# Hybrid decoder block on 8 cores: projection and middle stage joined in one program, gate products moved among the middle's steps in plain float32

### What does this kernel compute?

```python
ada = silu(c) @ w_ada + b_ada                      # shift, scale, gate, for both halves
u = rmsnorm(x, g_mix) * (1 + sc1) + sh1
z = u @ w_in      # qm, km, vm, om (512 each), i, f (4 each), q_lat 256, kv_lat 128, kr 32, gate_m, gate_a (1024 each)
qm, km = split(silu(causal_conv(concat(qm, km), conv_w, conv_b)))
hm = mlstm_chunkwise(qm / sqrt(128), km, vm, i, log_sigmoid(f))
hm = sigmoid(om) * (rms(hm) * g_mhead)             # 4 heads of 128
y_m = hm @ w_branch_m
cq, ckv = rmsnorm(q_lat, g_q_lat), rmsnorm(kv_lat, g_kv_lat)
oa = mla_attention(...)                            # 8 heads, queries cq @ w_uq, keys and values ckv @ w_ukv, rope
y_a = oa @ w_branch_a
y = sigmoid(gate_m) * y_m + sigmoid(gate_a) * y_a
h = x + gt1 * (y @ w_out)
u2 = rmsnorm(h, g_ffn) * (1 + sc2) + sh2
h = h + gt2 * ((silu(u2 @ w_g) * (u2 @ w_up)) @ w_ffn_out)
out = rmsnorm(h, g_final)
```

### What does the change do?

Project and mix become one program. A table fixes the buffer of each panel: all weights, w_ada pieces included, run through eight buffers (four, and then twelve, later). The query, query-latent, output-gate and branch-gate panels are multiplied unsplit, as plain float32 with a float32 copy of the core's own columns of u (one instruction stream per product where there were three). Query products move ahead of the values. The four gate column blocks are placed between the steps of mix; their sigmoids move to the tail. Fourteen of the 48 w_ada pieces are loaded after the numerators, and four are multiplied in the tail. Gains g_q and g_kv are applied in ScalarE evacuations. In front, c is loaded as one row and spread by a matmul; x is transposed raw, and the rms factor, spread by a matmul, is applied in the evacuation. The numerators move ahead of the heads' loop.

```diff
+LOAD_X = ada(0, 2)
+LOAD_KEYS = (P_KM, *ada(2, 4), P_KM + 1, *ada(6, 4), P_KM + 2, *ada(10, 4), P_KM + 3, *ada(14, 2))
+LOAD_VALUES = (*run(P_LV, 3), *ada(16, 2), P_V, *run(P_QM, 4), *run(P_QL, 2), *ada(18, 4), P_V + 1, P_V + 2, *ada(22, 3), P_V + 3, *ada(25, 3),
+               *run(P_OM, 4), *run(P_G, 4))
+LOAD_GATES = (*run(P_G + 4, 4), *ada(28, 2), *run(P_G + 8, 4), *ada(30, 2))
+LOAD_LAST_GATES = (*run(P_G + 12, 4), *ada(32, 2), *run(P_BM, 2))
+LOAD_BRANCH = (*ada(34, 2), P_BM + 2, *ada(36, 2), P_BM + 3, *ada(38, 6), *run(P_BA, 4))
+LOAD_TAIL = (*ada(44, 4), *run(P_OUT, NPANEL - P_OUT))
+LOADS = ((run(0, RAW + XP), LOAD_X + LOAD_KEYS + LOAD_VALUES + LOAD_GATES), (run(0, RAW), LOAD_LAST_GATES),
+         (run(0, RAW) + run(RAW + XP, XRAW), LOAD_BRANCH + LOAD_TAIL))
...
+def ada_dot(dve, m, i):
+
+    w = raw(m, NPANEL + i)
+    landed(dve, m, NPANEL + i)
+    dve.scalar_tensor_tensor(out=w, in0=w, scalar=1.0, in1=m.csil[:, :], op0=ALU.mult, op1=ALU.mult,
+                             accum_out=m.ada[:, i:i + 1]).then_inc(m.ada_done, 1)
...
+def whole_columns(pe, m, x, bank, n, k0, kn_, n0, start, stop):
+
+    landed(pe, m, n)
+    w = kn(raw(m, n), kn_)
+    for k in range(kn_):
+        mm = pe.matmul(banks(m, bank, n0), x[:, k0 + k, :], w[:, k, :], start=start and k == 0, stop=stop and k == kn_ - 1)
+    mm.then_inc(m.raw_used, 1)
...
             pe.wait_ge(const_landed, 16)
...
             def turn(t):
-                pe.wait_ge(x_normed, t + 1)
+                pe.wait_ge(x_landed[t // 2], 16)
                 if t >= 3:
-                    pe.wait_ge(*((xt_dve, t - 2) if t < 7 else (xt_act, 1)))
+                    pe.wait_ge(xt_scaled, t - 2)
...
+            pe.wait_ge(late_ready, 1)
+            for first in range(2):
+                for j in range(4):
+                    landed(pe, m, P_QM + j)
+                    w = kn(raw(m, P_QM + j), 2)
+                    for t in (first, first + 2):
...
+                            mm = pe.matmul(banks(m, t // 2)[:, t % 2 * HALO:(t % 2 + 1) * HALO], w[:, k, t * P:(t + 1) * P], u_late[:, 2 * j + k, :],
+                                           start=j + k == 0, stop=j == 3 and k == 1)
...
-            for i in range(4):
-                if i >= 2:
-                    pe.wait_ge(q_drained, i - 1)
-                for j in range(4):
-                    own_columns((6 + i) % 8, P_G + 4 * i + j, 2 * j, 2, BANK, j == 0, j == 3)
...
+        def on_sync(sp):
+            sp.wait_ge(m.w_used, P_QM)
             sp.dma_start(wuq[:, :, :], io.w_uq.rearrange("(k p) n -> p k n", p=P)).then_inc(w_landed, 16)
...
+            for n in LOAD_GATES + LOAD_LAST_GATES:
+                load(sp, m, n)
+            sp.wait_ge(num_done, 1)
+            for n in LOAD_BRANCH:
+                load(sp, m, n)
...
+            def gates(i, js):
+
+                if js[0] == 0:
+                    pe.wait_ge(*((g_drained, i) if i else (m.v_drained, 7)))
+                    pe.wait_ge(m.own_ready, 1)
+                for j in js:
+                    whole_columns(pe, m, m.uown, 1, P_G + 4 * i + j, 2 * j, 2, BANK, j == 0, j == 3)
...
+            gates(0, range(4))
...
             scores_t(0)
             pe.wait_ge(w_landed, 64)
...
             mm.then_inc(qup_done, 1)
+            scores_t(1)
+            gates(1, range(2))
...
             scores_t(2)
-            scores_t(3)
+            gates(1, range(2, 4))
...
+            gates(2, range(2))
+            scores_t(4)
+            gates(2, range(2, 4))
...
+            gates(3, range(2))
+            scores_t(6)
+            gates(3, range(2, 3))
+            scores_t(7)
+            gates(3, range(3, 4))
...
             scores(0)
             scores(1)
-            pe.wait_ge(qabs_split, 2)
-            scores_t(6)
-            scores_t(7)
+            numerators()
             for h in range(AH):
-                if h == 4:
-                    numerators()
                 turn(h)
...
+                if h < 6:
+                    dots(32 + 2 * h, 2)
+                if h in (3, 4, 5, 6):
+                    split_lo(dve, m, P_BM + h - 3)
...
+            for half in range(2):
+                act.activation(m.gsig[:, half * D:(half + 1) * D], m.gsig[:, half * D:(half + 1) * D], ACT.Sigmoid).then_inc(gsig_ready, 1)
             for n in range(P_BM + SLOTS, P_OUT + 4):
                 split_hi(act, m, n)
...
-            dve.wait_ge(m.w_used, P_BM + 4)
+            for i in range(44, 48):
+                ada_dot(dve, m, i)
+            dve.wait_ge(m.ada_done, 6 * KT)
+            c = COLS["b_gt2"][0]
+            dve.tensor_tensor(m.gcol[:, KT:2 * KT], m.ada[:, 5 * KT:6 * KT], m.cols[:, c:c + KT], ALU.add).then_inc(gcol_ready, 1)
+            dve.wait_ge(gsig_ready, 2)
+            dve.wait_ge(m.w_used, nth(P_BM + 4))
             own.then(dve.tensor_tensor(ym[:, :], banks(m, 2, D), m.gsig[:, 0:D], ALU.mult))
```

More of the change, by code:

```diff
@@ L52, with run, ada, places @@
 LVW, LVK, VW = LW + MD, 3, (MH - 1) * MD
[L53 to L59, removed]
+RAW, XP, XRAW, SLOTS = 4, 4, 8, 4
+NADA = 6 * KT
+def run(first, n):
+    return tuple(range(first, first + n))
+def ada(first, n):
+    return run(NPANEL + first, n)
+LOAD_X = ada(0, 2)
[8 more added lines that the diff above has]
+         (run(0, RAW) + run(RAW + XP, XRAW), LOAD_BRANCH + LOAD_TAIL))
+def places():
+    where, last, turns, position = {}, {}, {}, 0
+    for slots, loads in LOADS:
+        for n in loads:
+            slot = min(slots, key=lambda i: last[i][0] if i in last else -1)
+            where[n] = (slot, turns.get(slot, 0), last[slot][1] if slot in last else None)
+            last[slot] = (position, n)
+            turns[slot] = turns.get(slot, 0) + 1
+            position += 1
+    return where
 COLS = {}
 for _name, _n in (("b_sh1", KT), ("b_sh2", KT), ("b_sc1", KT), ("b_sc2", KT), ("b_gt1", KT), ("b_gt2", KT), ("g_mix", KT), ("g_ffn", KT),
-                  ("conv_w", CONV * 2 * MH), ("conv_b", 2 * MH)):
+                  ("conv_w", CONV * 2 * MH), ("conv_b", 2 * MH), ("g_kv", 1), ("g_q", QR // P)):
     COLS[_name] = (sum(n for _, n in COLS.values()), _n)
 NCOLS = sum(n for _, n in COLS.values())
-R_MH, R_Q, R_KV, R_BG = 0, MW, MW + QR, MW + QR + KVR
+R_MH, R_BG = 0, MW
 NROWS = R_BG + 2 * MH
@@ L76 @@
 NCONST = K_QVALID + HALO
+VORDER = (3, 4, 5, 6, 7, 0, 1, 2)
+WHERE = places()
 SCALE = AQK ** -0.5
@@ L137, in width @@
     return LVK * LVW if P_LV <= n < P_V else 2 * VW if P_V <= n < P_QM else PW
[L140 to L146, removed]
-def raw(m, n):
[L150 to L158, removed]
+def raw(m, n):
+    slot, w = WHERE[n][0], width(n)
+    return m.raw[:, slot, 0:w] if slot < RAW else m.xp[:, slot - RAW, 0:w] if slot < RAW + XP else m.xraw[:, slot - RAW - XP, 0:w]
@@ new lines, in landed, with whole, nth, load @@
+def landed(eng, m, n):
+    slot, turn, _ = WHERE[n]
+    eng.wait_ge(m.raw_landed[slot], 16 * (turn + 1))
+def whole(n):
+    return P_QM <= n < P_BM
+def nth(n):
+    return n if n < P_QM else n - (P_BM - P_QM)
+def load(sp, m, n):
+    slot, _, last = WHERE[n]
+    if last is not None:
+        if whole(last):
+            sp.wait_ge(m.raw_used, last - P_QM + 1)
+        elif last >= NPANEL:
+            sp.wait_ge(m.ada_done, last - NPANEL + 1)
+        else:
+            sp.wait_ge(m.w_lo, nth(last) + 1)
+    src = m.io.w_ada[n - NPANEL] if n >= NPANEL else m.io.panels[n, :, 0:width(n)]
+    sp.dma_start(raw(m, n), src).then_inc(m.raw_landed[slot], 16)
@@ L168, in split_lo @@
 def split_lo(dve, m, n):
[L169 to L172, removed]
+    dve.wait_ge(m.w_hi, nth(n) + 1)
+    if nth(n) >= SLOTS:
+        dve.wait_ge(m.w_used, nth(n) - SLOTS + 1)
+    dve.tensor_tensor(m.wlo[:, nth(n) % SLOTS, 0:width(n)], raw(m, n), m.whi[:, nth(n) % SLOTS, 0:width(n)],
                       ALU.subtract).then_inc(m.w_lo, 1)
@@ L244, in ada_pair @@
[L244 to L255, removed]
+        def on_sync(sp):
+            sp.dma_start(csil[0:1, :], io.c).then_inc(c_landed, 16)
+            sp.dma_start(m.ident, io.const[:, K_ID:K_ID + P]).then_inc(const_landed, 16)
@@ L275, in _, with on_pool @@
-        @block.gpsimd
-        def _(pool):
+            for n in LOAD_VALUES:
+                load(sp, m, n)
+        def on_pool(pool):
             own = Count(pool, m.pool_own)
@@ L502, in low @@
                     split_lo(dve, m, p)
-            affine(0)
-            low(P_KM, 1)
+            for t in range(NC - 2):
+                scaled(t)
+                if t == 3:
+                    dve.wait_ge(c_ready, 1)
+                    dots(0, 2)
+                    dve.wait_ge(b_ready, 1)
+                    affine(0)
+            low(P_KM, 1)
+            scaled(NC - 2)
+            scaled(NC - 1)
+            dve.wait_ge(aff_ready, 2)
+            dve.wait_ge(xt_scaled, NC)
+            dve.wait_ge(sq_done, NC)
+            step(dve.tensor_scalar(kn(temp[:, 0, :], NC), xs[:, :, 0:P], aff[:, 0:1], aff[:, KT:KT + 1], ALU.mult, ALU.add))
```

(217 more changed lines are left out.)

519 lines of the change are left out of this document (218 added, 301 removed).

### What does the profiler show before the change?

How to read it: one execution, slowest core, us unless ns; L and a number is a source line. 1 busy time by engine, 2 the same in 40 slices (tenths; PEclk the granted TensorE clock), 3 DMA queues, 4 the chain that set the end, 5 groups by cost and what they waited for, 6 DMA issues and landing times. The chain is left out here.

```text
span 424.7 us, 5200 instructions; the slowest of 8 cores (420.3 to 424.7 us)
## 1 busy us (share of the span) xinstructions
PE 364.3 (86%) x1870; PEld 308.0 (73%) x1870; DVE 304.6 (72%) x446; ACT 250.1 (59%) x369; POOL 36.7 (9%) x46
## 2 busy tenths in 40 slices
PE   0564999999999998777769999897949999999993
PEld 0463888899999995555567798785827888887872
DVE  1398889586987999665664334348389999998885
ACT  2665556446644435759596834255466988887761
POOL 0178000000300001000003500000000000000000
PEclk9996999999999999999878999988897999999997
DMA  7987999904599998787200009389854899999951
GB/s 196 335 295 251 253 322 313 310 15 148 197 304 338 317 319 253 246 274 216 88 2 0 2 0 265 132 191 342 260 198 149 264 320 339 341 320 327 336 180 49
DMA packets 26572, 95.64 MB, mean 225 GB/s; under 512 B 2801, under 2 KB 2801, under 8 KB 26546
## 3 DMA queue, kind: packets, MB, share of 16 engines
q1 hardware_dynamic: 26546, 95.31, 70.4%
HBM read 94.77 MB, written 0.52 MB: 224 GB/s over the span
## 5 line engine op out<-in xcount | busy, mean ns | idle before, releaser
L165 ACT ACTIVATE whi<-raw 128x1024 fp32r<-128x1024 f32 (+2 forms) x65 | 66.8, 1039 | 54.9 <-DMA raw<-in_panels 32.9
L172 DVE TENSOR_TENSOR wlo<-raw,whi 128x1024 fp32r<-128x1024 f32 (+2 forms) x65 | 77.2, 1200 | 23.6 <-ACT whi L165 22.9
L172 DVE TENSOR_TENSOR wlo<-xraw,whi 128x1024 fp32r<-128x1024 f32 x54 | 64.9, 1222 | 10.4 <-ACT whi L165 9.2
L165 ACT ACTIVATE whi<-xraw 128x1024 fp32r<-128x1024 f32 x54 | 56.4, 1059 | 18.0 <-PE ps L189 13.9
L187 PE MATMUL ps<-whi,uhi 128*128 128x296 f32 (+3 forms) x176 | 59.9, 340 | 8.0 <-DVE wlo L172 8.0
L188 PE MATMUL ps<-wlo,uhi 128*128 128x296 f32 (+3 forms) x176 | 58.9, 335 | 0.0
L189 PE MATMUL ps<-whi,ulo 128*128 128x296 f32 (+3 forms) x176 | 58.8, 334 | 0.0
L187 PEld LDWEIGHTS ps<-whi,uhi 128*128 128x128 f32 x176 | 33.1, 188 | 13.9 <-DVE wlo L172 8.3
L187 PE MATMUL ps<-uhi,whi 128*128 128x512 f32 (+1 forms) x96 | 34.9, 364 | 7.0 <-DVE ulo L498 7.0
L249 DVE SCALAR_TENSOR_TENSOR ada_raw<-ada_raw,csil 128x1024 f32<-128x1024 f32 x32 | 38.7, 1249 | 1.7 <-DMA ada_raw<-in_w_ada 1.7
L187 PE MATMUL ps<-whi,u2hi 128*128 128x512 f32 x88 | 36.9, 419 | 0.8 <-DVE u2lo L1270 0.8
(11 more groups left out here) (258 smaller groups left out, 686.4 us busy)
## 6 DMA issues: line engine op xcount, KB each, us to landing
raw<-in_panels SPq DMA_DIRECT2D x58, 512.0 KB, 7.8
xraw<-in_panels SPq DMA_DIRECT2D x54, 512.0 KB, 11.5
ada_raw<-in_w_ada SPq DMA_DIRECT2D x16, 1024.0 KB, 8.3
gsig<-in_w_ada SPq DMA_DIRECT2D x8, 1024.0 KB, 8.7
arena<-in_x SPq DMA_DIRECT2D x4, 1024.0 KB, 11.9
raw<-in_panels SPq DMA_DIRECT2D x4, 384.0 KB, 7.7
raw<-in_panels SPq DMA_DIRECT2D x3, 444.0 KB, 11.1
wuq<-in_w_uq SPq DMA_DIRECT2D x1, 768.0 KB
```

What stands on the lines that cost most here:

```text
L165: act.activation(m.whi[:, n % SLOTS, 0:width(n)], raw(m, n), ACT.Copy).then_inc(m.w_hi, 1)
L172: dve.tensor_tensor(m.wlo[:, n % SLOTS, 0:width(n)], raw(m, n), m.whi[:, n % SLOTS, 0:width(n)], ALU.subtract).then_inc(m.w_lo, 1)
```

### How long did it take before?

| | before |
|---|---|
| median of 3 runs | 427.03 us |
| the profiled execution, its time | 426.53 us |
| its span, slowest core | 424.7 us |
| TensorE (PE) busy | 364.3 us, 86% |
| VectorE (DVE) busy | 304.6 us, 72% |
| ScalarE (ACT) busy | 250.1 us, 59% |
| DMA moved | 95.64 MB, mean 225 GB/s |
| DMA share, 210 to 250 us | 0.01 or less |
| DMA share, 350 to 400 us | 1.00 |

### Did it help?

Run time went up by 1.8%.

The changed kernel takes 434.93 us (median of 10 runs) against 427.01 us for the kernel before (10 runs). The ratio is 1.0178, with a 95% interval of 1.016 to 1.0197: slower by 1.8%. All ratios here rest on runs in which no die ran slowed, and so do the times in microseconds worked out from them (ratio times 427).

The account below looks back on a forecast made before the run. The end was taken to hang on when TensorE begins the keys, its idle time from there to the tail, and what it multiplies. Sum: 427 - 4 - 12 - 2 + 9 + 2 = 420 us, range 411 to 428.

Parts of the forecast that it names:

- The front: Ahead of the keys: raw x turned as it lands, scale applied out of PSUM, starts TensorE earlier; 4 us off.
- The gates as fillers: Gate panels, stage border, ahead of scores: unsplit gates recover 12 of 14 us idle, about 2 us more by clock.
- The columns: Gate, output-gate and query-latent products: plain 512-column product 0.90 us against 0.70 in three steps; adds 9 us.
- The narrow query products: Query products, unsplit: cost taken as even, so nothing in the sum.
- The other side: Attention loop: two more dot products per head make it vector-bound, merge waits, fillers recover half; 431 us, slower 0.15.
- Its condition on the fillers: Part of the 431 us case: the gate fillers recover only half.
- The tail: Ahead of the branches' merge: four dot products of 1.25 us each on VectorE, two sigmoids on ScalarE; about 2 us more.

### Why was the prediction wrong?

The forecast was 420 us, faster by 1.6%. Measured were 434.93, slower by 1.8%.

**The front: 4 us off expected,** as x is transposed as it lands and no longer waits to be normed. That brought the start of the keys from 37.26 to 34.58 us, 2.7 us. The mechanism was right, the size a little high.

**The gates as fillers: 12 us of idle time and 2 us of clock expected.** Unsplit gate products, placed between the steps of the middle stage, were to fill TensorE's waits. Of the 14.1 us in which TensorE stood in the gate stage, at the stage border and ahead of the scores, 5.4 are left (1.17, 1.23 and 3.03): 8.7 recovered. The granted clock hardly rose in the last stretch (200 to 210 us), 0.87 against 0.83.

**The columns: 9 us expected,** as plain float32 products take longer than three reduced steps. Too much. A plain product of 512 columns takes 0.87 us, not 0.90 (six in 5.24 us, from 162.17 to 167.41) against 0.70 in three steps, so the gates and the output gate cost 40 x 0.17 = 6.9 us. The query latents cost 0.4: they are 256 columns wide, where the forecast priced them like the gates, at 512. The narrow query products, taken as even, were 3.5 us cheaper. Net 3.8 us.

The misses of these terms cancel, and that is luck. At the scores (the first product of the attention heads) the forecast stood at -4 - 12 - 2 + 9 = -9 us, and the trace shows a lead of 9.1 us: 2.7 in front, 9.5 us less idle time between the keys and the scores, and 3.1 us more busy time.

**The step that failed: everything between the scores and the tail was left out of the sum.** The sum went from the fillers straight to the tail and put the attention heads' loop, with the numerators moved ahead of it, at nothing. That stretch grew from 53.7 to 69.1 us, and this is the main cause of the slower kernel: the change put waits into the order of ScalarE and VectorE around the heads' loop. The early numerators (products of the mLSTM heads, now ahead of the loop) need two blocks of decays that stood on ScalarE behind the exponential of attention head 0: TensorE waited 4.5 us and the numerators ran 1.7 us longer, at a granted clock of 0.82 in place of 1.00. With those two blocks alone computed ahead of the exponential the kernel took 429.0 us in place of 434.6 (both by their ratio to the kernel before). Then VectorE stood, between the copies of the last heads, in front of a piece of w_ada that arrives late, since its buffer was freed only in the head before, and in front of the heads' normalization: TensorE waited 4.8 us at the last head. With the normalization alone behind the loop the time was 0.6 us less, within the noise, though the stretch was 2 to 6 us shorter on six of the eight cores. With the two last dot products and the normalization also behind the loop it took 422.4 us, 1.0% faster than the kernel before, and nothing was left out; how this gain divides between the two is open. So the order of three pieces of work turns the sign of the whole change: the stretch fell to 57.5 us. The rest of its loss, as far as the runs show, is VectorE's time for the late dot products: with these cut to 8 of 1024 columns as well, it took 52.4 us.

**The other side, named at 431 us: a loop bound by VectorE and fillers that recover half.** The place was right and the reason in part. With the twelve dot products of the loop cut to 8 columns the kernel was 3.4 us faster, and VectorE's wait for the late piece grew from 1.6 to 3.7 us. The numerators' wait was not among the reasons, though the diff shows their move; and the forecast weighed VectorE's work in a head but not the waits in its order. Its condition on the fillers did not come about: they recovered 8.7 of 14.1 us.

**The tail: 2 us expected,** for four dot products and two sigmoids ahead of the merge of the branches. It takes 1.3 us more, 150.3 against 149.0. TensorE idles 4.2 us more ahead of the merged branches (6.34 against 2.11), and some of it comes back as products that run at full clock: the sixteen small ones that spread the first gate vector take 1.95 us at a granted clock of 1.00, against 3.48 at 0.52. With the tail's four dot products cut to 8 columns the idle time fell to 3.7 us on the slowest core, where the rest was a late output panel, and to 2.1 on four others; the time fell by 1.0 us, within the noise. With the decays, the last two dot products of the loop and the normalization moved as told above, cutting all sixteen late products brought 422.4 down to 416.4 us. So late vector work is a real cost, which the time of the slowest core had largely hidden.

### What carries over to other kernels?

When work is moved as a filler, the sum has to go on through the stages behind it: for each moved item list what it now stands ahead of, in the queue of each engine, and whether its own inputs stand behind something that waits. A buffer shared by two streams ties them: a load that needs the buffer of a panel split in one step should not be consumed in the next. Cutting an operation to a few columns, with all loads and semaphores kept, separates its time from its wait at little cost. And where the metric is the slowest core, a theory is judged on the stretch of every core: a gain on six of eight can leave the time where it was.

### What did the runs show of the hardware?

Plain float32 is not dearer at every width. The narrow query products of 132 columns show it, before, in three steps, and after, as plain float32 (TensorE in order of time; the row of after holds eight products as sixteen instructions):

```profile
149.92 0.28 PE L189 MATMUL ps<-uhi,wlo 128*128 128x132 f32 x1
150.03 0.28 PE L187 MATMUL ps<-uhi,whi 128*128 128x132 f32 x1
```

```profile
107.64 1.96 PE L713 MATMUL ps<-gsig,raw 128*128 128x132 f32 x16
109.44 1.96 PE L713 MATMUL ps<-gsig,xp 128*128 128x132 f32 x16
```

Eight products of 256 columns, a little later in the same kernel, and the row behind them:

```profile
114.84 3.62 PE L256 MATMUL ps<-xp,gsig 128*128 128x256 f32 x16
118.10 0.52 PE L240 MATMUL ps<-whi,uhi 128*128 128x384 f32 x1
```

A reduced step of 132 columns follows the one before by 0.11 us, three take 0.33, and a plain product takes 1.80 / 8 = 0.225. At 256 columns it is 3 x 0.12 = 0.36 against 3.26 / 8 = 0.41 (from start to start of the rows; the length of the row, 3.62, runs past the next start), and at 512 columns 3 x 0.233 = 0.70 against 0.87. A reduced step at a quarter of the columns costs half as much and not a quarter, and hardly less than at 256 columns (0.11 against 0.12), while the plain product stays at 1.6 to 1.7 ns per column at all three widths. All of these ran at a granted clock of 1.00. The Trainium skill, in "FP8 and Floating Point Precision", section "TensorE Precision Notes", counts four passes through the array for true FP32. At 512 columns the trace has 0.87 / 0.233 = 3.7 reduced steps, close to that; at 132 columns it has 2.0, and there the measurement decides.
